# Trunk layer on eight cores: the 64-row tile of the down projection paired on the array's columns, and the samples' state update moved by eight steps

## The diff under test

In a down stage the order of the blocks changes: the column blocks are taken two at a time, first the sixteen 128-row blocks of the two, then their two 64-row blocks together. Of such a pair the even column block goes to PSUM partitions 0 to 63 and the odd one to partitions 64 to 127 of its own bank, that is, to the lower and the upper half of the array's columns, and the matmuls of the two alternate. Both blocks' waits stand ahead of the pair. In the last down stage the blocks keep their order, and its four 64-row blocks go in two pairs. The additions read the partitions that were written. The steps that carry the samples' state update move from 13, 15, ... 43 to 21, 23, ... 51.

```diff
-SAMP_STEPS = [13 + 2 * j for j in range(16)]
+SAMP_STEPS = [21 + 2 * j for j in range(16)]
...
 def dn_tile(x, last):
 
-    return (x % 4, x // 4) if last else (x // 9, x % 9)
+    if last:
+        return x % 4, x // 4
+    n, i = 2 * (x // 18), x % 18
+    return (n + i // 8, i % 8) if i < 16 else (n + i - 16, 8)
+
+
+def dn_rows(n, t):
+
+    return (0, 128) if t < 8 else (64 * (n % 2), 64 * (n % 2) + 64)
...
-                for x in range(36):
-                    m = dn_first(g) + x
-                    n, t = dn_tile(x, last)
+                x = 0
+                while x < 36:
+                    t = dn_tile(x, last)[1]
                     c0, R = OWN_TILES[t]
-                    if m == DN_WIDE + 2:
-                        e.wait_ge(u_S.sem, u_S.at[15])
-                    if m >= 4:
-                        e.wait_ge(f_ad.sem, f_ad.at[m - 2 if m < DN_WIDE + 2 else m - 4])
-                    elif m >= 2:
-                        e.wait_ge(f_ad.sem, f_ad.at[m - 2])
+                    group = [(dn_first(g) + y, dn_tile(y, last)[0]) for y in range(x, x + (2 if t == 8 else 1))]
+                    x += len(group)
+                    for m, n in group:
+                        if m == DN_WIDE + 2:
+                            e.wait_ge(u_S.sem, u_S.at[15])
+                        if m >= 4:
+                            e.wait_ge(f_ad.sem, f_ad.at[m - 2 if m < DN_WIDE + 2 else m - 4])
+                        elif m >= 2:
+                            e.wait_ge(f_ad.sem, f_ad.at[m - 2])
                     for i, (gg, kc) in enumerate(chunks):
-                        ins = e.matmul(ps[:R, dn_bank(m), :], lhsT=actT[gg % 2][:, kc, c0:c0 + R],
-                                       rhs=unit_view(ud + i // 2)[:, i % 2, 512 * n:512 * (n + 1)],
-                                       start=(i == 0), stop=(i == len(chunks) - 1))
-                    ins.then_inc(f_dn.sem)
+                        for m, n in group:
+                            r0, r1 = dn_rows(n, t)
+                            ins = e.matmul(ps[r0:r1, dn_bank(m), :], lhsT=actT[gg % 2][:, kc, c0:c0 + R],
+                                           rhs=unit_view(ud + i // 2)[:, i % 2, 512 * n:512 * (n + 1)],
+                                           start=(i == 0), stop=(i == len(chunks) - 1))
+                            if i == len(chunks) - 1:
+                                ins.then_inc(f_dn.sem)
...
             def add_down(m, n, t):
                 R = OWN_TILES[t][1]
                 rs = resid[t][:R, 512 * n:512 * (n + 1)]
+                r0, r1 = dn_rows(n, t)
                 e.wait_ge(f_dn.sem, f_dn.at[m])
                 if m < 36:
                     e.wait_ge(n_bf.sem, n_bf.at[t])
-                    fused(rs, rs, ALPHA, ps[:R, dn_bank(m), :], ALU.mult, ALU.add).then_inc(f_ad.sem)
+                    fused(rs, rs, ALPHA, ps[r0:r1, dn_bank(m), :], ALU.mult, ALU.add).then_inc(f_ad.sem)
                 else:
-                    tensor(rs, rs, ps[:R, dn_bank(m), :], ALU.add).then_inc(f_ad.sem)
+                    tensor(rs, rs, ps[r0:r1, dn_bank(m), :], ALU.add).then_inc(f_ad.sem)
```

## What the kernel has to compute

```python
D_MODEL = 2048
D_FF = 5632
...
def _layer(x, S0, buf, n_lead, ...):
    ...
    # per chunk: the state that is handed out (new_state_hgrn_sample)
    S = (jnp.exp(b_last[:, :, 0, :, None]) * S
         + jnp.einsum('bhsk,bhsv->bhkv', kc * jnp.exp(b_last - b), vc))
    ...
    h = _layernorm(ALPHA * x + mix, ln1_g, ln1_b)
    ff = (jax.nn.silu(h @ w_gate) * (h @ w_up)) @ w_down
    out = _layernorm(ALPHA * h + ff, ln2_g, ln2_b)
```

## Baseline

| | |
|---|---|
| time, median of 3 runs | 1992.46 us |
| the profiled execution's own time | 1991.35 us |
| its span, slowest core | 1989.8 us |
| spans of the eight cores | 1977.8 to 1989.8 us |
| PE busy | 1808.6 us (91%) |
| DVE busy | 905.7 us (46%) |
| chain that ended last | PE 80%, DVE 8%, issue 5%, DMA 3% |
| of it, down matmuls (L800) | 16% |
| one 128x512 addition on DVE (L1103) | 686 ns mean |

### Profiler output for the unedited kernel

The page is one execution under the profiler, slowest core; times in us unless marked ns, Lnnn a source line. Parts: engine busy times, 40 slices in busy tenths (PEclk is TensorE's granted clock), DMA queues, the critical chain, the costliest instruction groups (busy, mean ns, idle before and its releaser), DMA issues.

```text
span 1989.8 us, 30580 instructions; the slowest of 8 cores (1977.8 to 1989.8 us)
## 1 busy us (share of the span) xinstructions
PE 1808.6 (91%) x12016; PEld 1133.2 (57%) x12049; DVE 905.7 (46%) x1357; ACT 458.5 (23%) x772; POOL 416.9 (21%) x208
## 2 busy tenths in 40 slices
PE   1799876999999969988699999999999999999985
PEld 1699543666666648865345454556565655555632
DVE  4563355444444449583054545342515152433169
ACT  3574444333333332062000000000000000000122
POOL 4454110111111029158400000000000000000025
PEclk9899988999999989989799999999999999999988
DMA  9541954788888599617464948455355354453423
GB/s 206 132 139 28 89 54 37 67 77 75 75 74 76 58 207 162 85 11 90 87 124 91 164 91 143 105 76 85 43 86 69 59 85 65 64 85 51 77 64 138
DMA packets 298704, 178.81 MB, mean 90 GB/s; under 512 B 142905, under 2 KB 287473, under 8 KB 293299
## 3 DMA queue, kind: packets, MB, share of 16 engines
q0 software_dynamic: 257792, 115.35, 48.5%
q1 hardware_dynamic: 40481, 61.11, 9.9%
q10 hardware_dynamic: 292, 0.40, 0.1%
HBM read 274.22 MB, written 17.97 MB: 147 GB/s over the span
## 4 chain that ended last, share of the span: by engine, by line
PE 80%; DVE 8%; issue 5%; DMA 3%; POOL 2%; ACT 2%; DVEq 0%; ACTq 0%; SPq 0%; POOLq 0%
PE ps L678 18%; PE ps L760 16%; PE ps L763 16%; PE ps L800 16%; PE ps L504 6%; DVE arC L1103 4%; PE ps L720 3%; PE ps L661 2%; DMA arC<-xp 1%; DMA arC<-xo 1%; DVE arC L1138 1%; PE ps L621 1%; ACT arC L813 1%; POOL rsamp L1538 1%; PE ps L487 1%
## 5 line engine op out<-in xcount | busy, mean ns | idle before, releaser
L678 PE MATMUL ps<-arB,slots 128*128 128x363 bf16 (+1 forms) x2304 | 380.9, 322 | 2.7 <-ACT arC L813 2.7
L1103 DVE TENSOR_TENSOR arA<-misc,ps 128x363 bf16<-128x363 f32 x132 | 70.3, 533 | 579.3 <-ACT misc L813 579.3
L678 PEld LDWEIGHTS ps<-arB,slots 128*128 128x128 bf16 x2304 | 224.0, 99 | 135.3 <-issue 16.8
L813 ACT ACTIVATE misc<-ps 128x363 f32<-128x363 f32 (+4 forms) x149 | 69.1, 464 | 890.4 <-PE ps L763 889.9
L1103 DVE TENSOR_TENSOR arC<-arC,ps 128x512 f32<-128x512 f32 x320 | 218.4, 686 | 89.5 <-PE ps L800 66.4
L800 PE MATMUL ps<-slots,arA 128*128 128x512 bf16 (+1 forms) x988 | 246.6, 381 | 2.6 <-DVE arC L1103 1.1
L760 PE MATMUL ps<-arB,slots 128*128 128x363 bf16 (+1 forms) x1296 | 217.3, 322 | 19.4 <-DVE arA L1103 18.5
L763 PE MATMUL ps<-arB,slots 128*128 128x363 bf16 (+1 forms) x1200 | 197.3, 318 | 0.0
L760 PEld LDWEIGHTS ps<-arB,slots 128*128 128x128 bf16 x1296 | 126.6, 99 | 97.2 <-issue 25.4
L800 PEld LDWEIGHTS ps<-slots,arA 128*128 128x128 bf16 (+1 forms) x1008 | 95.3, 99 | 131.3 <-issue 28.9
L800 PE MATMUL ps<-arA 128*128 128x512 bf16 (+1 forms) x563 | 151.4, 380 | 15.4 <-DMA slots<-w_down 8.9
(11 more groups left out here) (164 smaller groups left out, 1844.9 us busy)
## 6 DMA issues: line engine op xcount, KB each, us to landing
slots<-w_in POOLq DMA_DIRECT2D x55, 512.0 KB, 9.2
arC<-xo SPq DMA_DIRECT2D x16, 1024.0 KB, 8.5
slots<-w_down POOLq DMA_DIRECT2D x14, 1024.0 KB, 9.7
slots<-w_gate POOLq DMA_DIRECT2D x13, 1024.0 KB, 13.7
slots<-w_up POOLq DMA_DIRECT2D x12, 1024.0 KB, 9.4
arA<-w_up POOLq DMA_DIRECT2D x9, 1024.0 KB, 9.5
arC<-xp SPq DMA_DIRECT2D x8, 1024.0 KB, 9.8
arA<-w_gate POOLq DMA_DIRECT2D x8, 1024.0 KB, 13.4
```

The lines of the kernel that those rows point to most:

```text
L678: ins = e.matmul(ps[:, gi, 0:c1 - c0], lhsT=wv[:, k, :], rhs=xnT[:, k, c0:c1], start=(k == 0), stop=(k == KC - 1))
L813: return e.activation(out=out, in_=in_, func=func, bias=bias, scale=scale)
L1103: return e.tensor_tensor(out=out, in0=in0, in1=in1, op=op)
```

## Expected

TensorE was taken to bound the down stages: -12.5 us from four-bank pairs, +3 us from two-bank stages and -0.7 us from the first stage's start made about -10 us. Predicted 1983 us, range 1979.5 to 1993.

## On the chip

Faster: a run takes 0.62% less time than it did.

| | before | after |
|---|---|---|
| median of 4 runs each, side by side | 1991.63 us | 1978.86 us (1977.21 to 1979.96) |
| ratio | | 0.9938, 95% interval 0.9927 to 0.995 |
| spans of the eight cores in the profiled execution | 1977.8 to 1989.8 us | 1967.6 to 1976.4 us |
| mean of the eight spans | 1982.9 us | 1972.2 us |

The time fell by 12.8 us; the mean of the cores' spans in the profiled executions by 10.7 us. In later comparisons some executions had cores at a lower granted clock, and the times given here are of the others alone: of the last comparison, 7 of the 17 of the kernel before and 6 of the 12 of the changed one.

The account below looks back on a forecast made before the run.

Parts of the forecast that it names:

- main mechanism: Down stages: if both column halves work at once, a pair takes 0.87 + 0.2 us instead of 2.1 us.
- twelve pairs with four banks: Six four-bank down stages, two pairs each: 1.05 us less per pair, about -12.5 us.
- pairs in the three two-bank stages: Waits around a pair cost +1.1 us mid-stage, 0 at a stage's end: about +3 us in three stages.
- no state addition ahead of the first down stage: First two-bank down stage no longer starts behind a state addition: about -0.7 us.
- gate-and-up stages: No term of their own; the prediction said only that the state steps move, forecast 0.
- last stage: Last down stage: VectorE's sample-row additions, one after another, set the end; pairs there give nothing.
- sum: All terms together: -10 us, a little less if the overlap of the two halves isn't full.

Follow-up runs that it names:

- the last comparison: The changed kernel again, no edit, beside the kernel before in five rounds: mean 1975.9 us against 1988.0 us, ratio 0.9939.

## Afterwards

### Why the prediction was right in its sum and missed in its range

The prediction was 1983 us, range 1979.5 to 1993; the measured median was 1978.86 us, 0.6 us below the range. Direction and main mechanism were right.

**Main cause.** The two 64-column halves of the array work at the same time. A block is four matmuls into one PSUM bank, and the ninth row tile fills only 64 columns. Two such blocks side by side, eight matmuls, take 0.99 us where one took 0.98 us, and each down stage with four PSUM banks went from 31.75 to 29.59 us; six of them make 13.0 us, as much as the whole kernel gained (12.8 us). The other changes behind the first gate matmul take 3.0 us back, and the time's further fall lies in how the eight cores stand to each other. With both blocks of a pair in the same half, all else alike, the stage took 31.30 us and the kernel 1992 us, where the kernel before took 1989.1 us beside it. So of 2.16 us a stage, 1.71 are the overlap and 0.45 are fewer changes between the 128-column and the 64-column form.

**The terms.** Forecast against what was measured (means of eight cores in the profiled executions):

| term | forecast | measured | by |
|---|---|---|---|
| twelve pairs with four banks | -12.5 us | -13.0 us | stages before and after |
| pairs in the three two-bank stages | +3 us | +2.9 us (+2.3 us on core 0) | stages with and without the pairs |
| no state addition ahead of the first down stage | -0.7 us | -0.8 us there, -0.35 us in the second | the move alone |
| gate-and-up stages | 0 | +0.7 us | stages before and after |
| last stage | 0 | +0.5 us | last down stage to the end, 86.53 to 87.07 us |
| sum | -10 us | -10.0 us | first gate matmul to the end, 1097.05 to 1087.01 us |

That the sum agrees to 0.1 us is in part luck: the four-bank gain was 0.5 us larger than forecast and the moved steps gave 0.5 us more in the down stages, and against that stand 0.7 us in the gate-and-up stages and 0.5 us at the end, both put at nothing. The move of the state steps by itself was worth 0.1 us over the whole stretch (1097.05 to 1096.98 us), not 0.7. It took three steps out of the gate-and-up stretch ahead of the first down stage and one out of the next, and put four into the fourth. That one grew by 2.63 us and the second shrank by 0.66 us, 0.66 us a step, but the first shrank by only 1.3 us for its three, where 2.0 would have balanced.

**The two-bank stages.** With two PSUM banks a block waits for the addition of the block two before it. The prediction said that a pair in the middle of a stage must wait 1.1 us behind the block ahead, and the block behind the pair again: so it was, with 3.05 us between the two blocks around the pair where 1.1 + 0.87 + 1.1 us were forecast. On core 1, counted from the start of the second down stage, the block ahead started at 15.31 us, the pair at 17.28 and the block behind it at 19.23. Without pairs in these stages the same blocks started at 15.40, 16.39 and 18.35 us. So the pair cost 0.88 us in the middle and not 1.1: the forecast gave the old order 1.97 us for the two blocks, and they took 2.09, and the block ahead of the pair came 0.09 us sooner. The whole stage cost 0.82 us on that core and 0.77 us on core 0. To this comes what the prediction did not have: in three of the 24 two-bank stages of the profiled execution TensorE's granted clock fell to its lower level (1.2 GHz) behind the two waits, for about 1.5 us each, 0.6 us on the mean of the cores.

**The last stage.** The prediction said that VectorE sets the end and pairs give nothing. That held, but they cost 0.3 us: the additions now read PSUM from partition 0 and from partition 64 in turn, two in a row take 1.39 us instead of 1.27, and the four of the samples start within 3.31 us instead of 2.99. With both blocks of a pair at partition 0 it is 2.99 us again. The other 0.2 us lie ahead of these additions and are no more than the scatter there (the kernel before with the moved steps alone has 86.84 us for the stage).

**The step that failed** is the last one, from the sum of -10 us to the time of the slowest core and the bound of the range at 1979.5 us. The sum is a change of a stretch of one core; the time is that of the slowest of eight. I put -10 us on a median of 1992.46 us and gave the faster side only 3.5 us below the forecast. But in the profiled execution before, the slowest core came to the first gate matmul at 892.7 us where the mean of the eight was 885.8, and ended 6.9 us above the mean of their spans; after, the slowest was 4.2 us above. Nearly all of the difference between the cores lies ahead of everything that changed: they reach the first gate matmul between 880.4 and 892.7 us before, between 880.1 and 890.0 us after, and their ends are as far apart as that (12.0 and 8.8 us). It comes in part from waits for the weights of the output projection. TensorE's waits by cause (us in total, times, longest), first of the slowest core before, then of a core of the same execution that ended at 1977.8 us:

```profile
PE ps L720 <- DMA slots<-w_o: 16.1, 1, 16.1
```

```profile
PE ps L720 <- DMA arB<-w_o: 6.4, 1, 6.4
PE ps L720 <- DMA slots<-w_o: 4.4, 1, 4.4
```

16.1 us against 10.8 us, which is 5.3 of the 12.3 us between the two at the first gate matmul. Another 4.4 us they were already apart when they began to wait for these weights (723.4 and 719.0 us), and what set them apart there isn't traced. The kernel before, run in two later comparisons, took 1988.0 us (mean of 7) and 1989.1 us, so 1992.46 us was a high level to start from.

**What stays open.** In ten executions each, the slowest core stood 5.1 us above the mean of its run before and 3.9 us after; and the mean itself fell by 10.7 us where the stretch accounts for 10.0, a difference within its standard error of 0.7 us. So 2 to 3 us of the measured 12 to 13 us are not traced to an instruction. The move of the state steps doesn't explain them (three runs of it alone: 1986.2 to 1991.2 us beside 1989.1 us). The work ahead of the first gate matmul is the same in both kernels, so chance is the likeliest, but that is argued and not shown. Why one addition of the second down stage came 0.34 us late before the move, and why three steps fewer ahead of the first down stage saved only 1.3 us, is open too. That the two waits around a pair brought the clock down in 5 of 48 such stages rests on their place alone; no run varied the waits by themselves, and why not in the other 43 isn't known.

### To carry to other kernels

Where a row tile leaves half of the array's columns idle, put two such blocks on the two halves: it gave 0.86 us for each pair of blocks of four 512-column matmuls, plus 0.2 us for the changes between the 128-column and the 64-column form that were saved. Their matmuls needn't alternate, but the PSUM banks must be there: with two banks the pairs took back 0.77 us a stage, and more where the clock fell behind the waits. Leaving them out there measured 1974.7 us (mean of 4), against 1977.6 us (mean of 2) in the same comparison for a kernel with pairs in all stages. And when a sum of stage lengths is set on a time of several cores, look first at how far the slowest stands above the others and where it got there, and widen the range by that.

### What the runs showed of the hardware

- Eight matmuls of two blocks A and B in program order A A A A B B B B, the blocks in different column halves, took as long as A B A B A B A B (stages of 29.60 and 29.59 us), and A's and B's first ones started together. The Trainium skill, "TensorE: Matmul & The Clock Gate", section "The mechanism", describes tiles that work side by side but has matmuls start strictly in program order. That order, with A's four 0.22 us apart, would not let B's first start beside A's; the measurement differs, and it decides.
- The overlap was full: 0.99 us from a pair's first matmul to the next block's, against 0.98 us for a single 64-row block, at a granted clock of 1.00. The same page, section "Measured speedup vs the span model", gives a measured speedup of 2.38 for three tiles of 32 columns; with two of 64 columns a pair took 0.99 us and its eight matmuls in one half 1.84 us, a factor of 1.9 with the form change in both.
- A VectorE addition of a 64x512 block behind one that read another group of partitions: two take 1.39 to 1.40 us instead of 1.27 to 1.28 us, and three such changes in a row of additions and statistics cost 0.32 us (3.31 against 2.99 us).
- TensorE's granted clock fell from 1.00 to 0.5 (1.2 GHz) behind two idle times of 0.94 and 0.90 us with only a pair of blocks between them, in 5 of 48 two-bank stages with such a pair; the next matmuls started 0.43 us apart instead of 0.22.
